# Expert numbers held on chip, scatters that accumulate, and a gate with one VectorE pass less

### What does this kernel compute?

```python
h2 = rmsnorm(r, norm_ffn[i])
r = r + moe(h2, w_router[i], b_router[i], w_gate[i], b_gate[i], w_up[i], b_up[i], w_down[i], b_down[i])
r = r + jax.nn.sigmoid(r @ w_ple_gate[i]) * (p[i] @ w_ple_proj[i])
return rmsnorm(r, norm_final)

def moe(...):                      # 1024 tokens, width 1024, top 4 of 32 experts, all float32
    top_val, top_idx = lax.top_k(logits, TOP_K)
    weights = jax.nn.softmax(top_val, axis=-1)
    ...
    g = lax.ragged_dot(xs, w_gate, sizes) + b_gate[e_sorted]
    u = lax.ragged_dot(xs, w_up, sizes) + b_up[e_sorted]
    g = jnp.minimum(g, SWIGLU_LIMIT)                     # 7.0
    u = jnp.clip(u, -SWIGLU_LIMIT, SWIGLU_LIMIT)
    a = (u + 1.0) * (g * jax.nn.sigmoid(SWIGLU_ALPHA * g))   # 1.702
    ys = lax.ragged_dot(a, w_down, sizes) + b_down[e_sorted]
    ...
    out = jnp.einsum('tk,tkd->td', weights.astype(y.dtype), y)
```

### What does the change do?

1. Each item's expert number was fetched from DRAM by a small load of its own, on the queue that carries the weights, and waited for. Now all numbers are loaded once before the loop and read from SBUF.
2. The scatters wrote each result row to its own slot of `ys` (4096 rows), and left out the rows without a token. Now they add into the residual `r1` in DRAM (`compute_op=ALU.add`); rows without a token go to extra rows behind it, one each. `combine` no longer loads `ys` nor sums four results: GpSimd's `pair` and VectorE's `gather_sum` are gone. The first tiles of `r1` are loaded in `combine` and no longer before it.
3. The activation of 512 columns was: min (DVE), sigmoid (ACT, from the clamped value), clip (DVE), `(u + 1) * g` (DVE), times the sigmoid (DVE). Now ScalarE computes `relu(7 - g)` from PSUM and then `sigmoid(1.702 * 7 - 1.702 * that)`, VectorE does the clip, `min(g, 7) * s` and `(u + 1) * that`. The small second tile keeps the old form.

```diff
             def expert_of(w):
-                sp.dma_start(e_sb[:, :], S["items"][0:1, bass.ds(w, 1)]).then_inc(e_in, 16)
-                sp.wait_ge(e_in, 16 * (w + 1))
-                held(sp, sp_held)
-                return sp.value_load(e_sb[0:1, 0:1], min_val=0, max_val=EXPERTS - 1)
+                at = ids_sb[0:1, w:w + 1] if isinstance(w, int) else ids_sb[0:1, bass.ds(w, 1)]
+                return sp.value_load(at, min_val=0, max_val=EXPERTS - 1)
...
-                nc.gpsimd.indirect_dma_start(out=S["ys"], out_offset=bass.IndirectOffsetOnAxis(ap=cur[:, 1:2].bitcast(U32), axis=0),
-                                             in_=y_rows[:, :], in_offset=None, bounds_check=NO_ROW - 1, oob_is_err=False).then_inc(y_out, 16)
+                nc.gpsimd.indirect_dma_start(out=S["r1"], out_offset=bass.IndirectOffsetOnAxis(ap=cur[:, 1:2].bitcast(U32), axis=0),
+                                             in_=y_rows[:, :], in_offset=None, compute_op=ALU.add).then_inc(y_out, 16)
...
             def sigmoid(w, first, h):
-                act.wait_ge(g_done, 2 * w + h + 1)
+                act.wait_ge(gu_ready, 2 * w + h + 1)
                 if h or not first:
                     act.wait_ge(a_done, 2 * w + h)
-                nc.scalar.activation(s_sb, g_sb, ACT.Sigmoid, scale=1.702).then_inc(s_done, 1)
+                if h == 0 and not first:
+                    act.wait_ge(a2_done, w)
+                nc.scalar.activation(s_sb, psb[2 * h][:, :], ACT.Relu, bias=limits[:, 0:1], scale=-1.0).then_inc(over_done, 1)
+                act.wait_ge(over_done, 2 * w + h + 1)
+                nc.scalar.activation(s_sb, s_sb, ACT.Sigmoid, bias=limits[:, 1:2], scale=-1.702).then_inc(s_done, 1)
...
-                v.tensor_scalar(g_sb, psb[2 * h][:, :], SWIGLU_LIMIT, None, ALU.min).then_inc(g_done, 1)
                 v.tensor_scalar(u_sb, psb[2 * h + 1][:, :], -SWIGLU_LIMIT, SWIGLU_LIMIT, ALU.max, ALU.min).then_inc(gu_read, 1)
+                dve.wait_ge(s_done, n + 1)
+                v.scalar_tensor_tensor(g_sb, psb[2 * h][:, :], SWIGLU_LIMIT, s_sb, ALU.min, ALU.mult).then_inc(g_done, 1)
                 dve.wait_ge(gu_read, n + 1)
                 dve.wait_ge(g_done, n + 1)
-                v.scalar_tensor_tensor(u_sb, u_sb, 1.0, g_sb, ALU.add, ALU.mult).then_inc(ug_done, 1)
-                dve.wait_ge(ug_done, n + 1)
-                dve.wait_ge(s_done, n + 1)
                 if not first:
                     dve.wait_ge(at_ready, n - 1)
-                v.tensor_tensor(a_rows[:, h, :], u_sb, s_sb, ALU.mult).then_inc(a_done, 1)
+                v.scalar_tensor_tensor(a_rows[:, h, :], u_sb, 1.0, g_sb, ALU.add, ALU.mult).then_inc(a_done, 1)
...
             def turn(i):
                 s = i % NB
-                pe.wait_ge(r2_done, i + 1)
+                pe.wait_ge(t_in[s], 16 * (i // NB + 1))
```

More of the change, by code:

```diff
@@ L1148, in _ @@
             pool.wait_ge(pool_step, 3)
-            g.iota(empty[:, :, 0:2].bitcast(U32), pattern=[[0, LIST // P], [0, 2]], base=NO_ROW, channel_multiplier=0).then_inc(pool_step, 1)
+            g.iota(empty[:, :, 0:1].bitcast(U32), pattern=[[0, LIST // P], [0, 1]], base=NO_ROW, channel_multiplier=0)
+            g.iota(empty[:, :, 1:2].bitcast(U32), pattern=[[1, LIST // P], [0, 1]], base=SEQ, channel_multiplier=LIST // P).then_inc(pool_step, 1)
             g.memset(rec[:, :, :, :], 0.0).then_inc(pool_step, 1)
@@ L1153, in _ @@
             g.iota(rec[:, :, :, 0].bitcast(U32), pattern=[[P, TT], [0, TOP]], base=0, channel_multiplier=1).then_inc(pool_step, 1)
-            g.iota(rec[:, :, :, 1].bitcast(U32), pattern=[[P * TOP, TT], [1, TOP]], base=0, channel_multiplier=TOP).then_inc(pool_step, 1)
+            g.iota(rec[:, :, :, 1].bitcast(U32), pattern=[[P, TT], [0, TOP]], base=0, channel_multiplier=1).then_inc(pool_step, 1)
             pool.wait_ge(list_clear, 16)
@@ L1322, in experts @@
         row_e = sb("row_e", [P, 4])
+        limits = sb("limits", [P, 2])
         nxt, nxt2, cur, cur2 = (sb(n, [P, REC]) for n in ("nxt", "nxt2", "cur", "cur2"))
         at2, at2_u = sb("at2", [P, 1]), sb("at2_u", [P, 1], U32)
-        e_sb, e_all, e_f = sb("e_sb", [1, 1], I32), sb("e_all", [P, 1], I32), sb("e_f", [P, 1])
+        ids_sb, e_all, e_f = sb("ids_sb", [1, P], I32), sb("e_all", [P, 1], I32), sb("e_f", [P, 1])
         PK = PLE // P
@@ L1350, in experts @@
         lead_done, rest_done, half_free, unit_free = sem("lead_done"), sem("rest_done"), sem("half_free"), sem("unit_free")
-        e_in, ea_in, list_in, list2_in, x_in, x2_in, y_out = (sem(n) for n in ("e_in", "ea_in", "list_in", "list2_in", "x_in", "x2_in", "y_out"))
+        ea_in, list_in, list2_in, x_in, x2_in, y_out = (sem(n) for n in ("ea_in", "list_in", "list2_in", "x_in", "x2_in", "y_out"))
         rows_clear = sem("rows_clear")
@@ L1354, in experts @@
         cur_ready, sel_ready = sem("cur_ready"), sem("sel_ready")
-        gu_ready, g_done, gu_read, s_done, ug_done, a_done = (sem(n) for n in ("gu_ready", "g_done", "gu_read", "s_done", "ug_done", "a_done"))
+        gu_ready, g_done, gu_read, s_done, over_done, a_done, limits_set = (
+            sem(n) for n in ("gu_ready", "g_done", "gu_read", "s_done", "over_done", "a_done", "limits_set"))
         at_ready, af_done, ar_done, xt_ready, xf_done, xr_done = (
@@ L1424, in _ @@
             sp.wait_ge(item_out, 16)
+            sp.dma_start(ids_sb[:, :], S["items"][0:1, :]).then_inc(item_back, 16)
             sp.dma_start(class_sb[:, :], S["items"][1:2, :]).then_inc(item_back, 16)
-            sp.wait_ge(item_back, 16)
+            sp.wait_ge(item_back, 32)
             held(sp, sp_held)
@@ L1435, in _ @@
             sp.wait_ge(unit_free, n * 6 + 2)
-            for name, to in (("r1", r), ("pp", pp)):
-                sp.dma_start(to, S[name][0:NB * P, :].rearrange("(i p) d -> p i d", p=P)).then_inc(next_in, 16)
+            sp.dma_start(pp, S["pp"][0:NB * P, :].rearrange("(i p) d -> p i d", p=P)).then_inc(next_in, 16)
             sp.wait_ge(unit_free, n * 6 + 4)
@@ L1440, in _ @@
                 sp.dma_start(to, I["w_ple_gate"][0][half * 4 * P:(half + 1) * 4 * P, :].rearrange("(k p) n -> p k n", p=P)).then_inc(next_in, 16)
-            sp.wait_ge(next_in, 64)
+            sp.wait_ge(next_in, 48)
         @block.gpsimd
@@ L1471, in body @@
                 held(pool, pool_held)
-                nc.gpsimd.indirect_dma_start(out=S["ys"], out_offset=bass.IndirectOffsetOnAxis(ap=cur[:, 1:2].bitcast(U32), axis=0),
-                                             in_=y_rows[:, :], in_offset=None, bounds_check=NO_ROW - 1, oob_is_err=False).then_inc(y_out, 16)
-                nc.gpsimd.indirect_dma_start(out=S["ys"].rearrange("n (g q) -> (n g) q", g=GR),
+                nc.gpsimd.indirect_dma_start(out=S["r1"], out_offset=bass.IndirectOffsetOnAxis(ap=cur[:, 1:2].bitcast(U32), axis=0),
+                                             in_=y_rows[:, :], in_offset=None, compute_op=ALU.add).then_inc(y_out, 16)
+                nc.gpsimd.indirect_dma_start(out=S["r1"].rearrange("n (g q) -> (n g) q", g=GR),
                                              out_offset=bass.IndirectOffsetOnAxis(ap=at2_u[:, 0:1], axis=0),
-                                             in_=y_rows2[:, :], in_offset=None, bounds_check=NO_ROW * GR - 1, oob_is_err=False).then_inc(y_out, 16)
+                                             in_=y_rows2[:, :], in_offset=None, compute_op=ALU.add).then_inc(y_out, 16)
                 pool.wait_ge(y_out, 32 * (w + 1))
@@ L1606, in _ @@
             act.wait_ge(items_done, 1)
-            act.wait_ge(item_back, 16)
+            act.wait_ge(item_back, 32)
             for s in range(2):
                 act.wait_ge(pp_out[s], 16 * (TT // 2))
+            act.wait_ge(limits_set, 1)
             last = loop(act, body) - 1
@@ L1776, in _ @@
             o.tell(v.tensor_copy(R.item_i[:, 0:1], R.item_e[:, :]), items_done)
+            v.memset(limits[:, 0:1], SWIGLU_LIMIT)
+            o.tell(v.memset(limits[:, 1:2], 1.702 * SWIGLU_LIMIT), limits_set)
             quarter = lambda j: row_e[:, j:j + 1]
@@ L1791, in _ @@
                 o.tell(v.tensor_tensor(t[rows, :], bias_raw[rows, n, :], t[rows, :].bitcast(F32), ALU.subtract), bias_done)
-            dve.wait_ge(item_back, 16)
+            dve.wait_ge(item_back, 32)
             last = loop(dve, body) - 1
@@ L1959, in _ @@
             pe.wait_ge(bias_done, 3)
-            pe.wait_ge(item_back, 16)
+            pe.wait_ge(item_back, 32)
             pe.sem_inc(unit_free, 6)
@@ L1977, in combine @@
         gain = sb("gain", [P, D])
-        ys = sb("ys", [P, NB, TOP, D])
-        part = sb("part", [P, D])
         r, pp = ring[:, 0:NB, :], ring[:, NB:2 * NB, :]
@@ L1988, in combine @@
         gain_in = sem("gain_in")
-        wl_done, wr_dve, wr_pool, pair_done, rl_done = (sem(n) for n in ("wl_done", "wr_dve", "wr_pool", "pair_done", "rl_done"))
+        wl_done, wr_dve, wr_pool, rl_done = (sem(n) for n in ("wl_done", "wr_dve", "wr_pool", "rl_done"))
```

(26 more changed lines are left out.)

### What did one profiled run look like?

One profiled execution on the slowest core, in us unless ns is written; L12 is line 12 of the kernel. 1 busy time (PEld: TensorE's weight loads), 2 busy tenths in 40 slices (PEclk: granted clock), 3 DMA queues, 4 the chain that ended last, 5 costly groups with the idle time before them and its releaser, 6 DMA issues. The chain is left out here.

```text
span 3129.3 us, 38075 instructions
## 1 busy us (share of the span) xinstructions
PE 2752.7 (88%) x12424; PEld 1772.2 (57%) x12425; DVE 2009.6 (64%) x3287; ACT 1099.8 (35%) x1433; POOL 461.5 (15%) x510
## 2 busy tenths in 40 slices
PE   2887999999998995799989999999899999889867
PEld 1464544444575583466666666565666666666545
DVE  4764589999477554455666556565656555665577
ACT  3202421110233211444444444444544444444421
POOL 0000034110000302211111111121111111111120
PEclk9958999999998997899999999999999999999978
DMA  3343001011100534876876877586967767885753
GB/s 92 54 72 88 27 27 54 31 47 67 44 1 4 183 121 112 290 273 248 311 288 257 297 263 290 206 316 228 338 221 287 273 249 258 311 315 213 287 197 132
DMA packets 275269, 576.86 MB, mean 184 GB/s; under 512 B 50429, under 2 KB 61970, under 8 KB 274166
## 3 DMA queue, kind: packets, MB, share of 16 engines
q1 hardware_dynamic: 241078, 532.28, 48.2%
q0 software_dynamic: 20496, 36.06, 3.2%
q10 hardware_dynamic: 13616, 7.50, 1.0%
HBM read 535.29 MB, written 52.12 MB: 188 GB/s over the span
## 5 line engine op out<-in xcount | busy, mean ns | idle before, releaser
L1506 ACT CAST d_leads<-ring 128x1536 fp32r<-128x1536 f32 x272 | 398.5, 1478 | 507.0 <-PE banks L1831 465.6
L1624 DVE TENSOR_TENSOR rest_y<-ring,d_leads 128x1536 fp32r<-128x1536 f32 x136 | 239.0, 1758 | 305.5 <-ACT d_leads L1506 305.5
L1829 PE MATMUL banks<-d_leads,d_xl 128*128 128x512 f32 x816 | 375.7, 460 | 0.0
L1624 DVE TENSOR_TENSOR d_rests<-ring,d_leads 128x1536 fp32r<-128x1536 f32 x136 | 236.1, 1756 | 198.9 <-ACT d_leads L1506 198.9
L1830 PE MATMUL banks<-d_leads,d_xr 128*128 128x512 f32 x816 | 318.5, 390 | 0.0
L1822 PE MATMUL banks<-d_w_d,d_af 128*128 128x512 f32 x272 | 170.4, 760 | 120.0 <-issue 120.0
L1822 PE MATMUL banks<-ring,d_xf 128*128 128x512 f32 x544 | 262.2, 604 | 1.9 <-issue 1.9
L1506 ACT CAST d_leads<-d_w_d 128x1536 fp32r<-128x1536 f32 x136 | 198.5, 1475 | 146.7 <-PE banks L1831 146.7
L923 PE MATMUL banks<-hT,b_wring 128*128 128x512 f32 x512 | 222.3, 592 | 0.0
L1829 PE MATMUL banks<-d_leads,d_al 128*128 128x512 f32 x408 | 205.6, 504 | 0.0
L1830 PEld LDWEIGHTS banks<-d_leads,d_xr 128*128 128x128 f32 x816 | 153.9, 189 | 61.5 <-issue 32.8
(11 more groups left out here) (413 smaller groups left out, 4928.3 us busy)
## 6 DMA issues: line engine op xcount, KB each, us to landing
ring<-w_gate SPq DMA_DIRECT2D x136, 1024.0 KB, 5.5
ring<-w_up SPq DMA_DIRECT2D x136, 1024.0 KB, 10.2
d_w_d<-w_down SPq DMA_DIRECT2D x136, 1024.0 KB, 7.5
e_ys<-s_ys SPq DMA_DIRECT2D x8, 2048.0 KB, 11.0
b_wring<-w_in SPq DMA_DIRECT2D x7, 2048.0 KB, 7.9
a_x_all<-x SPq DMA_DIRECT2D x8, 512.0 KB, 11.4
s_mix_s<-b_buf SPq DMA_DIRECT2D x16, 256.0 KB, 2.0
s_gate_a<-b_buf SPq DMA_DIRECT2D x16, 256.0 KB, 2.0
```

The costliest lines, as they stand in the source:

```text
L1506: nc.scalar.copy(lead[h % SLOTS], raw(u, t, slice(0, SPLIT))).then_inc(lead_done, 1)
L1624: v.tensor_tensor(rest[h % SLOTS], raw(u, t, slice(0, SPLIT)), lead[h % SLOTS].bitcast(F32), ALU.subtract).then_inc(rest_done, 1)
L1829: mm(to[t], l[:, k, :], lead[h % SLOTS][:, k, :], start=False, stop=False)
```

### How long did it take before?

| what | value |
|---|---|
| median of three runs | 3135.63 us (3127.72 to 3138.33) |
| the profiled execution, its own time | 3130.95 us |
| its span in the profile | 3129.3 us |
| busy in the span | PE 88%, PEld 57%, DVE 64%, ACT 35%, POOL 15% |
| expert loop, 1350 to 2940 us | PE busy 1462.26 of 1590 us, DVE 966.36, ACT 730.43, POOL 244.68; PEclk 0.96; DMA share 0.75 |
| 2970 to 3000 us | PE busy 1.97 of 30 us, DVE 17.09, ACT 8.71; PEclk 0.50 |
| 3000 to 3050 us | PE busy 44.37 of 50 us, DVE 42.37; PEclk 0.95 |
| 3050 to 3129 us | PE busy 57.25 of 79 us, DVE 61.01; PEclk 0.88 |

### What did the forecast say?

The prediction took TensorE to bound the expert loop, busy 1462 of 1590 us. It wrote its sum as 3135.6 - 37 - 10 - 28 + 5 = 3061 us, range 3020 to 3110.

### What happened to the run time?

Run time went down by 2.8%.

| | before | after |
|---|---|---|
| median | 3133.43 us (3127.72 to 3138.33, 4 runs) | 3047.0 us (3034.94 to 3090.44, 4 runs) |
| ratio of after to before | | 0.9716, 95% interval 0.9676 to 0.9756 |
| the profiled execution, its own time | 3130.95 us | 3054.94 us |
| its span in the profile | 3129.3 us | 3053.0 us |
| first to last item's last bias matmul (33 items) | 1336.2 to 2963.3 us: 1627.1 us | 1336.2 to 2918.5 us: 1582.3 us |

The kernel is 2.8% faster. The run of 3090.44 us, which had a lower granted clock (0.901) than the others, counts in the median of the table and not in the ratio, which rests on runs of 3034.94 to 3054.94 us. Of the 76.3 us between the two profiled spans 44.8 us came out of the expert loop and 31.5 us out of what follows it.

The account below looks back on a forecast made before the run.

Parts of the forecast that it names:

- ScalarE is free about 1.6 us sooner: Expert loop, before the second down unit: ScalarE's casts start earlier because the gate reads PSUM; 1.1 us per item, 37 us.
- 10 us for the first half's activation: Expert loop: the first half's activation is ready 0.7 us sooner, where TensorE waited about 0.5 us in most items.
- 28 us in `combine`: Stage after the loop: 18 us from an earlier end of the weight split, 10 us from shorter tiles.
- the start: Start of combine: without the first load and two tiles' sums the weight split ends at about 2990, 18 us gained.
- The steady part: Later tiles of combine: VectorE sheds three passes of 1.24 us per tile, TensorE becomes the limit at about 12 us; 10 us.
- 5 us for the scatters: Accumulating scatters: expected to land before the list copy that waits; contention and the slower last scatter cost an estimated 5 us.
- nothing from the expert number: Expert loop: reading expert numbers from SBUF should give nothing, since weights reach TensorE early.
- holds up the weight queue: Expert loop, an aside: the fetch of the expert number delays the queue that carries the weights; no gain was priced.
- The slower side: Accumulating scatters over 20 us make list copy and activation some 9 us late per item; slower kernel given chance 0.07.
- The 3340 us: Kernel time forecast if an accumulating scatter takes over 20 us and each item's activation comes some 9 us late.

### Why was the prediction right, and where its steps were not?

The forecast was 3061 us, with a range of 3020 to 3110, and 3047.0 us were measured. The direction and the size held, but part of that is luck: the largest term came from a cause that gives nothing by itself, and a term that was left out filled the gap. The sum is also not what its terms make: 3135.6 - 37 - 10 - 28 + 5 is 3065.6 us, not 3061.

**The main cause.** Each part was also changed alone: the gate took the kernel from 3131.5 to 3078.7 us, 52.8 us less, the accumulating scatters with the shorter `combine` gave 29.1 us, and the expert numbers nothing that can be told. So the gate is the larger cause. It acts through a stall of TensorE before the second down unit of nearly every item. The stall is the tail of a chain on VectorE: the gate's last pass, 1.4 us until the next turn of the loop, two subtractions of the next item's weights (3.43 us), the subtraction of the turned activation (0.55 us). The new gate takes one pass of 0.69 us out of it, and with the gate changed alone the stall's mean fell from 3.64 to 2.95 us, 22 us in all; with the shorter stall TensorE also spent less time at half clock, which gave 25 us more, and its 10.3 us of waits for the first half's activation went. With the two weight subtractions moved behind the activation, the old gate took 2975.7 us and the new 2959.4 us: with the chain cut short the gate is worth 16 us and no more.

**The step that failed: "ScalarE is free about 1.6 us sooner", 1.1 us per item, 37 us.** Sooner it was, but with ScalarE's half of the new gate alone and VectorE's four passes kept, the kernel took 3136.7 us, against 3131.5 us before: an early ScalarE by itself gives nothing. ScalarE's cast began 1.8 us ahead of TensorE's turning of the activation there, and 0.2 us ahead of it in the kernel before, so the 1.6 us were right and the gain from them was not. In an item of the kernel before the two engines' chains ended at nearly the same time (timeline of VectorE):

```profile
2067.75 0.69 DVE L1681 TENSOR_TENSOR d_a_rows<-d_gsu 128x512 f32<-128x512 f32 x1
...
2069.94 3.43 DVE L1624 TENSOR_TENSOR d_rests<-ring,d_leads 128x1536 fp32r<-128x1536 f32 x2 [1.50 <-ACT d_leads L1506]
```

VectorE's last gate pass ended at 2068.44, and 1.37 us later, at 2069.81, it could have begun the weight subtraction; it did at 2069.94, when ScalarE's first cast was there. I followed the releaser that the row names, ScalarE's cast, and took the other path for free. What is removed from one of two nearly equal chains saves only their difference. From this it would follow that the new gate needs both its halves, ScalarE's early start so as not to become the later one. That ScalarE's half gives nothing without VectorE's saved pass was measured; the saved pass without the early sigmoid was not, so that side is argued only.

**The term left out: the clock.** The matmuls that follow the stall run at half the clock. Before, TensorE was granted 0.50 of full speed from 2073.9 to 2078.0 us, right after standing idle for 3.8 us, and 1.00 from 2080 on. That is the lower of its levels, 1.2 GHz. The page "TensorE: Matmul & The Clock Gate" of the Trainium skill says under "What's actually happening" that the granted share is either half or all. The windows of this case agree, if a mean between the two, such as the 0.62 from 2078 to 2080, is taken as a window with a change in it. The four matmuls of 512 columns right behind the stall took 3.75 us, as the forecast had before its eyes, where the same four take 1.88 us elsewhere, and it priced only the idle time. With the shorter stall TensorE's busy time in the loop, for the same 7663 matmuls, fell from 1498.4 to 1473.1 us with the gate alone and to 1478.9 us in the whole change. So 37 us were forecast from one cause, and 22 us of stall and 20 to 25 us of clock came from another and its echo.

**Right: 10 us for the first half's activation.** TensorE's 22 waits for it, 10.3 us in all, are gone.

**Right in sum, off in its parts: 28 us in `combine`.** The scatters with the shorter `combine` alone gained 29.1 us, and in the whole change the stretch behind the loop fell by 31.5 us. The row that the forecast took for the first matmul, 28.6 us after the stage's first load, is the third round of the first tile's product; TensorE's first matmul of the stage came at 2997.54, 17.3 us after that load. From the load to that third round it is 15.0 us in the kernel after, so the start, forecast at 18 us, gave about 14, because ScalarE's casts and GpSimd's two weight subtractions behind them, 5.7 us together, now hold it. The steady part was forecast at 10 and gave about 18, the rest of the 31.5: a tile takes 11.79 us instead of 15.89.

**Not seen: 5 us for the scatters.** At the median they land in 7.0 us instead of 5.6, and VectorE, whose list copy waits for them, shows no wait in the loop. With the scatters and the shorter `combine` alone the loop was 3.3 us longer, less than two executions of one kernel differ by, so a small cost stays open. From the last bias matmul to the first load of `combine` it was 16.9 us before and 17.1 us after.

**Right: nothing from the expert number.** With the expert numbers read from SBUF alone the kernel took 3129.5 us, a ratio of 0.9993 with 1 inside its interval. TensorE shows no wait for weights in the loop. The aside that the fetch "holds up the weight queue" was mostly wrong: in four of five items looked at, the queue's next load came 0.03 us after VectorE's selectors, for which it waits anyhow, and only in one did the fetch hold it, for 3.5 us.

**The slower side** asked for scatters of over 20 us; they took 7 us at the median and 10.5 us at most. The 3340 us given for it do not come out of its own terms: 9 us in each of 34 items on top of 3061 us are 3367 us.

### What carries over to other kernels?

Before you price an engine that becomes free earlier, look at what the other engines on the same wait were doing: where two chains end at nearly the same time (0.13 us apart here), shortening one gives no more than the difference, and the releaser that the profile names is only the later one. Where a short result (0.55 us here) that the bottleneck waits for stands in program order behind long work that nobody needs yet, move it ahead: that swap, on ScalarE and VectorE both, gave 159 us with the old gate (3135.0 to 2975.7), more than the whole change under study. And price an idle gap of TensorE together with the matmuls behind it, by their measured time against that of the same shape elsewhere.

### What did the runs show of the hardware?

A shorter stall gave as much again in faster matmuls: with the new gate alone 22 us less idle time before the second down unit and 25 us less busy time of TensorE. With the stall nearly gone the granted clock of the loop went from 0.98 to 1.00, and the busy time from 1473.1 to 1440.5 us.

In `combine` before, VectorE's sums took nearly three times as long while GpSimd was adding. Timeline of the kernel before, VectorE:

```profile
2989.70 1.22 DVE L2065 TENSOR_TENSOR e_part<-e_ys 128x1024 f32<-128x1024 f32 x1 [1.09 <-DMA e_ys<-s_ys]
2990.96 3.25 DVE L2066 TENSOR_TENSOR ring<-ring,e_part 128x1024 f32<-128x1024 f32 x1
...
3007.45 1.29 DVE L2074 TENSOR_TENSOR e_r_rest<-banks,e_r_lead 128x512 fp32r<-128x512 f32 x2
...
3010.76 1.22 DVE L2066 TENSOR_TENSOR ring<-ring,e_part 128x1024 f32<-128x1024 f32 x1
...
3013.27 1.29 DVE L2074 TENSOR_TENSOR e_r_rest<-banks,e_r_lead 128x512 fp32r<-128x512 f32 x2
```

and GpSimd at the same time:

```profile
2989.76 3.37 POOL L2025 TENSOR_TENSOR e_ys<-e_ys 128x1024 f32<-128x1024 f32 x1 [21.41 <-DMA e_ys<-s_ys]
2993.09 6.60 POOL L2030 TENSOR_TENSOR ring_rest<-ring,e_w_lead 128x1024 fp32r<-128x1024 f32 x2
2999.66 9.98 POOL L2025 TENSOR_TENSOR e_ys<-e_ys 128x1024 f32<-128x1024 f32 x3
```

The same sum takes 1.22 us when GpSimd is idle and 3.25 us, about the length of one GpSimd sum, when it is not. The very first sum began 0.06 us before GpSimd did and took 1.22 us. The two subtractions at 3007.45, which read one input from PSUM (`banks`), took 1.29 us beside a busy GpSimd and the same 1.29 us at 3013.27 beside an idle one. The page "GPSIMD Engine Reference" of the Trainium skill says under "Specifications" that the engine's SBUF interfaces are shared with VectorE, with contention where a VectorE instruction has two SBUF inputs. The trace agrees: 3.25 us for the sums, with both inputs in SBUF, and no change for the subtractions. Five of the first tiles' sums took 3.25 to 3.29 us instead of 1.22, about 10 us more for VectorE, while the two pairs that GpSimd added for these tiles would have been 2.4 us of VectorE's time, an estimate from the 1.22 us. So there GpSimd's work cost VectorE more than it spared it.

An accumulating scatter of 128 rows of 4 KB kept GpSimd 1.63 us instead of 1.03 us, landed in 7.0 us instead of 5.6 us at the median, and showed no cost for the kernel beyond what two executions differ by. Its items are kept apart by a wait for each one's landing. The page "DMA: Bandwidth & Descriptors" of the Trainium skill says under "Two DMAs through the same engine are not ordered" that only the completion semaphore orders two DMAs. What happens without the wait no run here shows.
